# Decode-state updates of the gated heads: rank-one matmuls from masked rows in place of broadcast transposes

**Profiler page.** The page is one execution under the profiler, slowest core; times in us unless marked ns, Lnnn a source line. Parts: engine busy times, 40 slices in busy tenths (PEclk is TensorE's granted clock), DMA queues, the critical chain, the costliest instruction groups (busy, mean ns, idle before and its releaser), DMA issues.

```text
span 1127.6 us, 13347 instructions
## 1 busy us (share of the span) xinstructions
PE 1065.0 (94%) x5367; PEld 702.6 (62%) x5367; DVE 373.1 (33%) x902; ACT 258.1 (23%) x534; POOL 93.1 (8%) x138
## 2 busy tenths in 40 slices
PE   7999999899999799999999799999897999999996
PEld 4888777667788645454544687888676544444443
DVE  1246554554411521111112334454224311212124
ACT  2532221114210311010101236554413010000002
POOL 1111110322100200000000000001212000000000
PEclk9999999899999899999999999999899999999999
DMA  8632222552483289999999642222177399999991
GB/s 358 234 145 80 80 80 84 218 224 85 157 347 119 96 338 413 422 421 421 421 422 426 258 150 80 78 80 80 40 298 298 150 422 416 421 421 422 421 416 45
DMA packets 35650, 284.30 MB, mean 252 GB/s; under 512 B 4184, under 2 KB 5592, under 8 KB 6264
## 3 DMA queue, kind: packets, MB, share of 16 engines
q1 hardware_dynamic: 33552, 268.52, 59.0%
q0 software_dynamic: 1536, 14.32, 3.0%
q10 hardware_dynamic: 496, 0.53, 0.1%
HBM read 268.05 MB, written 15.40 MB: 251 GB/s over the span
## 4 chain that ended last, share of the span: by engine, by line
PE 87%; DVE 5%; DMA 4%; ACT 2%; issue 1%; POOL 0%; ACTq 0%; DVEq 0%; POOLq 0%
PE bank L1140 18%; PE bank L717 13%; PE bank L1164 9%; PE bank L1297 6%; PE bank L1016 5%; PE bank L1176 5%; PE bank L1125 4%; DMA ring<-in_w_up 4%; PE bank L1284 3%; PE bank L800 2%; PE bank L802 2%; PE bank L1068 2%; PE bank L773 1%; PE bank L1042 1%; PE bank L1062 1%; PE bank L1050 1%
## 5 line engine op out<-in xcount | busy, mean ns | idle before, releaser
L1140 PE MATMUL bank<-ring,A 128*64 128x512 f32 x880 | 223.0, 592 | 2.9 <-issue 1.7
L717 PE MATMUL bank<-xT,ring 128*128 128x264 f32 x704 | 171.8, 392 | 0.0
L717 PEld LDWEIGHTS bank<-xT,ring 128*128 128x128 f32 x704 | 131.4, 192 | 32.5 <-issue 13.1
L1140 PEld LDWEIGHTS bank<-ring,A 128*64 128x64 f32 x880 | 73.8, 137 | 124.6 <-issue 124.5
L1164 PE MATMUL bank<-ring,W 128*64 128x512 f32 x448 | 113.4, 595 | 0.9 <-ACT W L1592 0.9
L1297 PE MATMUL bank<-xT,ring 128*128 128x264 f32 x320 | 84.6, 397 | 3.6 <-ACT A L1636 3.6
L2143 DVE TENSOR_TENSOR W<-W,bank 128x512 f32<-128x512 f32 x16 | 11.0, 687 | 204.4 <-PE bank L1140 204.4
L1164 PEld LDWEIGHTS bank<-ring,W 128*64 128x64 f32 x448 | 34.9, 137 | 60.9 <-issue 59.8
L1297 PEld LDWEIGHTS bank<-xT,ring 128*128 128x128 f32 x320 | 57.3, 193 | 13.8 <-issue 5.8
L1176 PE MATMUL bank<-W,A 128*128 128x264 f32 x256 | 63.5, 392 | 1.7 <-issue 1.7
L1140 PE MATMUL bank<-A 128*64 128x512 f32 x144 | 63.5, 592 | 0.2 <-DMA ring<-in_w_up 0.2
(11 more groups left out here) (310 smaller groups left out, 1264.5 us busy)
## 6 DMA issues: line engine op xcount, KB each, us to landing
ring<-in_w_gate SPq DMA_DIRECT2D x56, 1024.0 KB, 13.6
ring<-in_w_down SPq DMA_DIRECT2D x56, 1024.0 KB, 13.5
ring<-in_w_up SPq DMA_DIRECT2D x54, 1024.0 KB, 16.3
ring<-in_w_ab SPq DMA_DIRECT2D x11, 2048.0 KB, 7.8
ring<-in_w_c SPq DMA_DIRECT2D x8, 2048.0 KB, 14.0
A<-in_w_up SPq DMA_DIRECT2D x10, 1024.0 KB, 16.1
ring<-in_w_oab SPq DMA_DIRECT2D x4, 2048.0 KB, 10.9
A<-in_w_gate SPq DMA_DIRECT2D x8, 1024.0 KB, 12.7
```

Of the source, the lines that this page charges most:

```text
L717: mm = pe.matmul(ab_bank(m)[:, 0:T], slot(AB_IN0 + m // 4, 8)[:, c, (m % 4) * P:(m % 4 + 1) * P], xT[:, c, :], start=(c == 0), stop=(c == ...
L1140: mm = pe.matmul(bank[i][64 * j:64 * j + 64, :], xg[:, 2 * (pair % 2) + j, c, :], slot(n0 + 6 * pair + 2 * i + j, 8)[:, c, :], start=(c == ...
```

**Old kernel.**

| what | value |
|---|---|
| time, median of 3 runs (lowest to highest) | 1124.64 us (1124.39 to 1129.38) |
| the profiled execution: its time, its span | 1129.38 us, 1127.6 us |
| TensorE busy, share of the span | 1065.0 us, 94% |
| VectorE busy | 373.1 us, 33% |
| ScalarE busy | 258.1 us, 23% |
| GpSimd busy | 93.1 us, 8% |
| share of TensorE in the chain that ended last | 87% |
| mean DMA rate | 252 GB/s |
| mean granted TensorE clock | 0.979 |

**Task.**

```python
def step(S, inp):                      # one chunk; the 8 decode sequences have a chunk of one token
    qb, kb, vb, gb = inp
    G = jnp.cumsum(gb, axis=1)
    G_last = G[:, -1]
    ...
        q_dec = qb * jnp.exp(G)
        k_dec = kb * jnp.exp(G_last[:, None] - G)
        s_dec = jnp.exp(G_last)[..., None]
    o = ...
    S = S * s_dec + jnp.einsum('bshk,bshv->bhkv', k_dec, vb)
    return S, o
```

**Modification.** The decode update is now formed whole on TensorE. For each head `turn_rows` makes, with the identity as the moving operand, rows of k and v (8 decode tokens, in partitions 64 to 71 of bank 2), one matmul for k and one for each 128 values. VectorE copies the v rows to SBUF (`vdec`) and writes `kmask`: for each of the 8 sequences a matrix of rows that is k in that sequence's row and zero in the others. GpSimd clears the 64 partitions of both areas once for each layer. An update is then one matmul for each sequence, with the 64 partitions of `kmask[b]` as the stationary operand and the v rows as the moving one (128 x 256 out in layer 0, 128 x 128 in layer 1). VectorE adds it with the decay in the same instruction, `S = S * decay + update`, and the decay multiplications of ScalarE are gone. Semaphores are renamed to match.

```diff
--- before.py
+++ after.py
@@ -424,6 +424,10 @@
             names["ktm"] = area(b + 1536, NC, P)
             names["vtm"] = area(b + 2048, NC, 256)
 
+            names["vdec"] = area(b + 1536, 256)[DR:DR + NB, :]
+            names["kmask"] = area(b + 2048, NB, P)[DR:DR + NB, :, :]
+            names["vdec_rows"] = area(b + 1536, 256)[DR:P, :]
+            names["kmask_rows"] = area(b + 2048, NB, P)[DR:P, :, :]
             return names
         SC = area(6144, 2, NP)
         ST = W[:, 6656:8704].rearrange("p (i c v) -> p i c v", i=2, c=NC)
@@ -541,6 +545,17 @@
             st.settle()
             pool.sem_inc(sem("consts_made"), 1)
 
+            def clear_rows():
+
+                for h in range(2):
+                    hb = head_area(h)
+                    st.add(pool.memset(hb["vdec_rows"], 0.0))
+                    st.add(pool.memset(hb["kmask_rows"], 0.0))
+                st.settle()
+                pool.sem_inc(sem("rows_cleared"), 1)
+
+            clear_rows()
+
             def store_prompt_state(layer, h, dv, dst_p):
 
                 pool.wait_ge(sem("heads_states_ready"), 4 * layer + h + 1)
@@ -621,7 +636,7 @@
             st.add(pool.memset(s_xdec[:, :], 0.0))
             st.add(pool.memset(s_bmask[:, :, :], 0.0))
             st.settle()
-            pool.sem_inc(sem("ssd_rows_cleared"), 1)
+            pool.sem_inc(sem("rows_cleared"), 1)
             store_states(GLA_ST0, 4, gla_s, "gla_stored")
             gate_head_gla(1)
             pool.dma_start(conv_rows, convout).then_inc(sem("conv_stored"), 16)
@@ -748,6 +764,15 @@
                                               va(h, j)[:, c * C:(c + 1) * C], ident[:, :])
                     tr.then_inc(sem("heads_v_turned"), 1)
 
+                def turn_rows(h):
+
+                    if h >= 2:
+                        pe.wait_ge(sem("heads_normed"), H0 + h - 1)
+                    for j, rows in enumerate([ka(h)] + [va(h, j) for j in range(J)]):
+                        tr = pe.matmul(bank[2][DR:DR + NB, j * P:(j + 1) * P], rows[:, NP:T], ident[:, :], start=True,
+                                       stop=True)
+                    tr.then_inc(sem("heads_rows_turned"), 1)
+
                 def scores(h):
 
                     hb, n = head_area(h), H0 + h
@@ -776,14 +801,16 @@
 
                 def decode(h, q):
 
+                    hb, n = head_area(h), H0 + h
+                    if q == 0:
+                        pe.wait_ge(sem("heads_kmask_ready"), n + 1)
                     for i in quarters(layer, q):
                         if i >= 1:
                             pe.wait_ge(sem("heads_dec_updated"), F0 + F * h + i)
                         for b in range(per * i, per * (i + 1)):
-                            for j in range(J):
-                                tr = pe.transpose(dec_update(b, dv)[:, j * P:(j + 1) * P],
-                                                  va(h, j)[:, NP + b:NP + b + 1].to_broadcast([P, P]), ident[:, :])
-                        tr.then_inc(sem("heads_dec_spread"), 1)
+                            mm = pe.matmul(dec_update(b, dv), hb["kmask_rows"][:, b, :], hb["vdec_rows"][:, 0:dv],
+                                           start=True, stop=True)
+                        mm.then_inc(sem("heads_dec_update_ready"), 1)
 
                 def outputs(h):
                     hb, n = head_area(h), H0 + h
@@ -802,7 +829,6 @@
                                 pe.matmul(o, ST[:, h % 2, c - 1, j * P:(j + 1) * P], hb["QD"][:, s], start=False, stop=True)
                         if j == 0:
                             fill(h, 8)
-                    pe.wait_ge(sem("heads_queries"), n + 1)
                     pe.wait_ge(sem("heads_dec_updated"), F0 + F * (h + 1))
                     if h + 1 < nh:
                         pe.wait_ge(sem("heads_kv_copied"), 3 * n + 6)
@@ -826,7 +852,7 @@
 
                 def sums(h):
                     n = H0 + h
-                    pe.wait_ge(sem("heads_queries"), n + 2 if h + 1 < nh else n + 1)
+                    pe.wait_ge(sem("heads_kmask_ready"), n + 2 if h + 1 < nh else n + 1)
                     pe.wait_ge(sem("heads_squared"), n + 1)
                     for j in range(J):
                         mm = pe.matmul(bank[2][:, 0:T], ones[:, :], SQ[:, j, :], start=(j == 0), stop=(j == J - 1))
@@ -835,6 +861,7 @@
                 turn_v(0)
                 if layer == 0:
                     feed(4)
+                turn_rows(0)
                 between()
                 scores(0)
                 update(0)
@@ -854,6 +881,8 @@
                     fill(h, 4)
                     decode(h, 2)
                     fill(h, 5)
+                    if h + 1 < nh:
+                        turn_rows(h + 1)
                     fill(h, 6)
                     decode(h, 3)
                     fill(h, 7)
@@ -1429,22 +1458,12 @@
                     st.settle()
                     act.sem_inc(sem("heads_squared"), 1)
 
-                def decay_states(h):
-
-                    if h == 0:
-                        for i in range(2):
-                            slot_ready(act, (HG_ST0 if layer else GLA_ST0) + i)
-                    for b in range(NB):
-                        s = decode_state(layer, h, b)
-                        mul = act.activation(s, s, ACT.Copy, scale=decx[:, h, b:b + 1])
-                    mul.then_inc(sem("heads_decayed"), 1)
-
                 exps(layer, 1)
                 st.run(act.activation(decx[:, 0:nh, :], (gkg[:, 0:4, NP:T] if layer == 0 else A[:, 8:16, NP:T]), ACT.Exp))
+                act.sem_inc(sem("dec_exps"), 1)
                 copy_v(0)
                 between()
                 copy_k(0)
-                decay_states(0)
                 for h in range(nh):
                     if h + 1 < nh:
                         copy_v(h + 1)
@@ -1454,8 +1473,6 @@
                     fill(h, 1)
                     if h + 2 < nh:
                         exps(layer, h + 2)
-                    if h + 1 < nh:
-                        decay_states(h + 1)
                     fill(h, 2)
                     squares(h)
                     if layer == 1 and h == nh - 2:
@@ -1765,10 +1782,18 @@
                     st.settle()
                     dve.sem_inc(sem("heads_prepared"), 1)
 
-                def queries(h):
-
-                    st.run(dve.tensor_scalar(QS[:, h % 2, :], qa(h)[:, NP:T], scale, None, ALU.mult))
-                    dve.sem_inc(sem("heads_queries"), 1)
+                def decode_rows(h):
+
+                    hb, n = head_area(h), H0 + h
+                    st.add(dve.tensor_scalar(QS[:, h % 2, :], qa(h)[:, NP:T], scale, None, ALU.mult))
+                    dve.wait_ge(sem("heads_rows_turned"), n + 1)
+                    dve.wait_ge(sem("rows_cleared"), 3 if layer else 1)
+                    st.add(dve.tensor_copy(hb["vdec"][:, 0:dv], bank[2][DR:DR + NB, P:P + dv]))
+                    st.add(dve.tensor_tensor(
+                        hb["kmask"], bank[2][DR:DR + NB, 0:P].rearrange("p (o k) -> p o k", o=1).to_broadcast([NB, NB, P]),
+                        ident[DR:DR + NB, DR:DR + NB].rearrange("p (b o) -> p b o", o=1).to_broadcast([NB, NB, P]), ALU.mult))
+                    st.settle()
+                    dve.sem_inc(sem("heads_kmask_ready"), 1)
 
                 def mask(h):
                     dve.wait_ge(sem("heads_scores_ready"), (H0 + h) + 1)
@@ -1794,13 +1819,13 @@
 
                 def decode(h, q):
 
-                    if q == 0:
-                        dve.wait_ge(sem("heads_decayed"), H0 + h + 1)
+                    if h == 0 and q % 2 == 0:
+                        slot_ready(dve, (HG_ST0 if layer else GLA_ST0) + q // 2)
                     for i in quarters(layer, q):
-                        dve.wait_ge(sem("heads_dec_spread"), F0 + F * h + i + 1)
+                        dve.wait_ge(sem("heads_dec_update_ready"), F0 + F * h + i + 1)
                         for b in range(per * i, per * (i + 1)):
                             s = decode_state(layer, h, b)
-                            up = dve.scalar_tensor_tensor(s, dec_update(b, dv), ka(h)[:, NP + b:NP + b + 1], s,
+                            up = dve.scalar_tensor_tensor(s, s, decx[:, h, b:b + 1], dec_update(b, dv),
                                                           ALU.mult, ALU.add)
                         up.then_inc(sem("heads_dec_updated"), 1)
 
@@ -1827,7 +1852,8 @@
                 prep(1)
                 prods(0)
                 mask(0)
-                queries(0)
+                decode_rows(0)
+                dve.wait_ge(sem("dec_exps"), layer + 1)
                 states(0)
                 for h in range(nh):
                     decode(h, 0)
@@ -1841,7 +1867,7 @@
                         mask(h + 1)
                     decode(h, 2)
                     if h + 1 < nh:
-                        queries(h + 1)
+                        decode_rows(h + 1)
                     if h + 2 < nh:
```

(2 more changed lines are left out.)

**Forecast.** TensorE's own time was taken to bound the gated heads: 13 + 13.5 us for update matmuls and 4 + 6 us for turned rows, about 36.5, less 2 us of waits, on 1124.6 us gave 1159 us, range 1142 to 1168.

**After the run.** Change in run time: +3.6%.

| | before | after |
|---|---|---|
| time, median (lowest to highest), us | 1127.01 (1124.39 to 1132.27, 4 runs) | 1168.48 (1163.97 to 1170.62, 4 runs) |
| ratio, 95% interval | | 1.0356 (1.0303 to 1.0411) |
| the profiled execution: its time, its span, us | 1129.38, 1127.6 | 1166.53, 1164.8 |
| TensorE busy, us | 1065.0 | 1103.8 |
| VectorE busy, us | 373.1 | 392.4 |

The change costs 41.5 us by the medians. In the profiled executions TensorE's busy time grew by 38.8 us, the span by 37.2 us. (The earlier median of 1124.64 us was of three of the four runs before.) ScalarE lost 31.3 us of work, and the time shows none of it.

A forecast was written before the change was run, and what follows sets the result against it.

The forecast's parts named there:

- TensorE's own added time in the gated heads: Both stretches of gated heads: TensorE, busy without a gap, sets the end; its added work is about +36.5 us.
- turned rows: Three matmuls in 4 heads, two in 8, 0.22 us each, plus 0.35 us switching per group: +4 and +6 us.
- update matmuls instead of transposes: Layer 0: +0.82 us for each of 16 quarters, +13 us; layer 1: +0.84 for each of 16 halves, +13.5 us.
- passage to and from 64 partitions: Around each group of update matmuls: about 0.2 us on the way in and 0.2 us on the way out.
- waits given back: Layer 0: TensorE waited 1.8 us for VectorE's update; 2 us taken off in all.
- That TensorE sets the end of each head: Gated heads: TensorE has no gap, VectorE and ScalarE are busy about half the time or less, DMA far from its load.
- The price of the 64 partitions: Read from an existing group of four 128-column matmuls on 64 partitions: 1.08 us where the plain pace gives 0.86.
- ScalarE's relief: Gated heads: the decay work taken from ScalarE lies off the path, so TensorE's time still sets the end.
- VectorE's new work: Gated heads: two VectorE instructions more for each head, for which it has room.
- That nothing behind absorbs the time: Behind the heads: expert transfers wait for slots that come free at the end of the same stretches, so nothing is absorbed.
- The way to the other side that was named: Switching doesn't recur, matmuls hide in issue gaps, ScalarE's relief shortens both stage starts: about 1122 us; chance of faster 0.03.

**Why the prediction was right, and what it left out.**

The prediction was 1159 us, in a range of 1142 to 1168, which is 34.5 us over the 1124.6 us that it started from; measured were 1168.48 against 1127.01 us, +41.5 us, with a ratio of 1.0356 (1.0303 to 1.0411). The direction and the mechanism held, and the increase was forecast 7 us too small. The upper bound as a time was passed by 0.5 us; as an increase it was 43.4 us, and the measured one lies inside.

**The main cause is TensorE's own added time in the gated heads: 34.7 us of the 41.5.** It was forecast from a group of matmuls on 64 partitions that the kernel before already had. It was then measured in the trace after, and by taking the parts out one at a time. With the update matmuls turned back into transposes and the turned rows made for the first head of each layer alone, the two executions at a clock of about 0.98 took 1129.94 and 1130.63 us, and the head periods were those of the kernel before, 35.12 and 16.73 us.

| part | forecast, us | in the trace after, us | taken out alone |
|---|---|---|---|
| update matmuls instead of transposes, 16 quarters and 16 halves | 13 + 13.5 | 16 x 0.82 + 16 x 0.84 = 26.6 | head periods 39.34 to 36.07 and 19.15 to 17.47 us, time 1168.5 to 1146.6 us |
| of this, passage to and from 64 partitions (gone when all 128 are read) | 12.8 | 32 x 0.4 = 12.8 | periods to 37.77 and 18.37 us, time to 1152.5 us |
| turned rows | 10 | 4 x 0.95 + 8 x 0.73 = 9.6 | periods to 38.38 and 18.42 us, time to 1160.9 us |
| waits given back | -2 | about -1.5 in layer 0 | |
| lower granted clock | none | 6.5 in one head, about 3 over the whole profiled execution | |

**That TensorE sets the end of each head** was right. TensorE was busy for 35.00 of 35 and 20.00 of 20 us in both kernels. The head period (from one head's reads of the decode states to the next head's) grew by 4.21 us at the first of layer 0, against 4 x 0.82 + 0.95 = 4.23 us from the chain, and by 2.42 us in layer 1, against 2 x 0.84 + 0.73 = 2.41 us. Nothing else is needed to account for these heads.

**The price of the 64 partitions** was the step that brought the forecast near: by their passes alone the new updates cost only 13.8 us more. Letting them read all 128 partitions, with nothing else changed, took a group of four from 1.08 to 0.89 us and the two projections behind it from 1.09 to 0.89 us, the head periods to 37.77 and 18.37 us and the kernel to 1152.5 us. The trace shows the way in: ahead of 29 of the 32 groups on 64 partitions TensorE loaded no weights under the matmuls before, 10.3 us in all, and one weight load of 0.19 us then stands in the open; on 128 partitions that happened ahead of one group. The Trainium skill, page "TensorEngine Tiling (Array Packing)", section "Key Properties", says that changing the tiling mode drains the engine; if a group on 64 partitions is such a change of mode, which no record here names, the 0.2 us on either side of each group agree.

**ScalarE's relief brings nothing**, as forecast from its place off the path. Its busy time fell from 258.1 to 226.8 us, but the kernel before with just these 96 multiplications left out took 0.9999 (0.9975 to 1.0023) of its time.

**VectorE's new work costs nothing**, as forecast, although VectorE was busy before for 20.1 of 35 us, somewhat more than the half that the forecast put as the bound. It makes the rows in about 1.5 us for each head in layer 1, and waits there for TensorE anyway; making them for two heads of each layer alone left the periods at 39.34 and 19.15 us and the time at 1169.1 us.

**The waits given back** were 1.5 us in layer 0, where 2 us were taken off. TensorE's wait for VectorE's updates in layer 0 went from 1.8 to 0.7 us; the second and third head period of this layer grew by 3.77 and 2.23 us, where the chain alone gives 4.23 and, without turned rows, 3.28 us, so 0.5 and 1.05 us came back there.

**That nothing behind absorbs the time** was right: the part of the kernel behind the last head took 312.1 us in the profiled execution before and 315.2 us after (mean clock 0.98 and 0.97), and the part between the heads of the two layers 505.7 and 505.3 us.

**The term that was missing is the granted clock**, which the forecast's sum left out without a reason. The five recorded executions of the changed kernel had clocks of 0.978, 0.977, 0.974, 0.974 and 0.971, mean 0.975; 42 further executions of the kernel before had a mean of 0.979; 34 of them had 0.978 or more, and all but one of these took at most 1130.82 us. With both of TensorE's new works taken out, executions of one and the same program took 1130 us at 0.98 and 1138 to 1141 us at 0.97, which is about 10 us for 0.01; by that, 0.004 is 4 us. So 26.6 + 9.6 - 1.5 = 34.7 us of work, and by estimate 4 us of clock, of the 41.5 us. Of the 2.8 us that are left about 2 us lie in the comparison: the 42 executions of the kernel before have a median of 1128.9 us, and the four in the result 1127.01 us. What then is left is well within the interval of the ratio (34 to 46 us).

In the profiled executions the sum closes by itself. A head in the middle of layer 1, with TensorE busy in all of 786 to 796 us, ran at 0.50 and took 25.64 instead of 19.15 us, 6.5 us more. But the kernel before lost more to the lower clock between the two layers (0.98 against 0.99). What a clock of 0.979 over 1127.6 us and one of 0.977 over 1164.8 us take off full speed is, by estimate, 23.7 and 26.8 us, so the clock cost 3.1 us in all; with the 34.7 us of work that is 37.8 us, and the span grew by 37.2 us. The Trainium skill, page "TensorE: Matmul & The Clock Gate", Part 1, tells of a gate that activity opens; this stretch fell to the lower clock with TensorE busy throughout, so here the measurement decides against that rule alone.

What brings the lower clock stays open. It came in seven of nine executions with both of TensorE's new works out, in seven of twelve even where most of VectorE's rows were out as well, and in 8 of 42 of the kernel before, at 0.970 to 0.975. Leaving ScalarE's decays out of the kernel before didn't bring it: all ten executions had 0.976 or more. So VectorE's rows of the later heads aren't needed for it. Transfers at that moment aren't either: in the kernel without most of the turned rows the clock fell in the middle of layer 1 while the DMA share was 0.00. Whether the first turned rows, the combined decay and update, or GpSimd's clearing of the rows has part in it wasn't tried.

**The way to the other side that was named**, matmuls hidden in gaps and ScalarE's relief shortening the stage starts, to 1122 us, had no part: the price of the passage recurred in every group, TensorE had no gap in which to hide the matmuls, and the relief was worth nothing.

**What to carry to other kernels.**

Where TensorE is busy without a gap, price a rewrite by TensorE's passes first, and only then by what it takes off other engines: here 96 ScalarE instructions less were worth 0 us, and of 36 us more on TensorE all but 1.5 us were paid. An f32 transpose of 128 columns took 0.11 us in the chain and an f32 matmul of 128 columns 0.22 us, so the same columns out cost twice as much as matmuls, even in layer 0, where half as many instructions made them. A short group on fewer partitions between groups on 128 costs its passage in and out: 0.4 us, nearly half of what each group of updates took on 128 partitions (0.89 us), so keep such groups at 128 partitions where there is room for zeroed rows. That alone would not save this change: reading all 128 partitions still took 1152.5 us, 2.3% over the kernel before. Laying such groups side by side, so that fewer passages are needed, wasn't tried.

**What the runs showed of the hardware.**

- A group of matmuls on 64 partitions between groups on 128: 0.2 us on the way in and 0.2 us on the way out, the same for two matmuls of 256 columns (1.06 us) as for four of 128 (1.08 us). Its first weight load (0.19 us) didn't run under the matmuls before it, as it did when the same group read 128 partitions.
- A group with 8 columns of weights on 128 partitions (the turned rows) had 0.1 us on the way in and 0.2 us on the way out (0.53 us for two matmuls of 128 columns in layer 1, then 1.98 instead of 1.78 us).
- The granted clock fell to 0.50 for about 13 us in the middle of gap-free TensorE work: once each in the heads of layer 1 of the changed kernel (+6.5 us on one head), of that without turned rows (+6.5 us) and of that without VectorE's rows (+6.5 us).
- One and the same program took 1130 us at a mean granted clock of 0.98 and 1140 us at 0.97. Where in it the clock was lower in the 1140 us executions isn't shown.
